# Hybrid-head step: first weight tiles in three pieces, squares into free PSUM columns, output in three parts

## The diff under test

- The first two weight tiles come in three pieces (k tiles 0-1, 2-3, 4-7) instead of two, and x2 and x3 are loaded between the second and the third. `small` is issued from ScalarE's queue. ScalarE, VectorE and PE take the pieces in the new order.
- The sums of squares of the last two columns (`stat` 2) go into unused columns of the bank of ka1's third chunk, so none of the three waits for an evacuation; qa0 and the first chunk of xb0 swap their slots.
- The subtraction `wl` of xb0's tile moves from GpSimd to VectorE, behind `xo`; ScalarE's rounding of that tile is placed ahead of its table load.
- At the end ScalarE squares y from PSUM and VectorE evacuates with the post-norm weight after it. The scale and the residual are done in three parts of 3, 3 and 2 tiles, all on VectorE, each stored on its own.

```diff
 MIX_TILES = [slice(0, 2), slice(2, 6), slice(6, 8)]
+Y_PARTS = [slice(0, 3), slice(3, 6), slice(6, 8)]
 MIX = ["ga0", "ga1", "gb0", "gb1", "gb2", "gb3", "gc0", "gc1"]
...
 RING_W, RING_F, RING_C = 3, 3, 3
-CUT = 2
-SQUARES = [(0,), (1,), (2, 3), (4, 5), (6,), (7,)]
+PIECES = [slice(0, 2), slice(2, 4), slice(4, KT)]
+SQUARES = {2: (0,), 3: (1,), 4: (2, 3), 5: (4, 5), 6: (6,), 7: (7,)}
 W_SLOT = [t if t <= RING_W else (t - 1) % RING_W for t in range(NT)]
...
 STAT_COLS = [slice(0, 512), slice(512, S), slice(S, TW)]
-FIRST_SLOTS = {("stat", 0): 6, ("stat", 1): 7, ("stat", 2): 6,
+FIRST_SLOTS = {("stat", 0): 6, ("stat", 1): 7, ("stat", 2): 3,
                ("big", "ka0", 0): 0, ("big", "ka0", 1): 1, ("big", "ka0", 2): 2,
                ("big", "ka1", 0): 4, ("big", "ka1", 1): 5, ("big", "ka1", 2): 3}
-NEXT_SLOTS = {("own", "qa0"): 7, ("big", "xb0", 0): 6}
+NEXT_SLOTS = {("own", "qa0"): 6, ("big", "xb0", 0): 7}
...
 BANK = {j: SLOT_BANK[s] for j, s in SLOT.items()}
+USE_NO["stat", 2], USE_NO["big", "ka1", 2] = 0, 1
...
+        def sums(c):
+            n = STAT_COLS[c].stop - STAT_COLS[c].start
+            j = ("stat", c)
+            return ps[:, BANK[j], CW:CW + n] if c == 2 else bank(j, n)
         def banks(job):
...
-            def load_part(t, cols, done):
-                sync.dma_start(wraw[t][:, cols, :], a["w_in"][COL[W_ORDER[t]] // P][:, cols, :]).then_inc(done, 16)
+            def load_piece(t, i):
+                sync.dma_start(wraw[t][:, PIECES[i], :], a["w_in"][COL[W_ORDER[t]] // P][:, PIECES[i], :]).then_inc(w_piece[t][i], 16)
...
-            load_part(0, slice(0, CUT), w_head[0])
-            sync.dma_start(small[:], a["small"]).then_inc(small_in, 16)
+            load_piece(0, 0)
             load_x(0)
-            load_part(1, slice(0, CUT), w_head[1])
+            load_piece(1, 0)
             load_x(1)
-            for t in range(2):
-                load_part(t, slice(CUT, KT), w_in[t])
-            for k in range(2, KT):
+            load_piece(0, 1)
+            load_piece(1, 1)
+            load_x(2)
+            load_x(3)
+            load_piece(0, 2)
+            load_piece(1, 2)
+            for k in range(4, KT):
                 load_x(k)
...
                 if kind == "yend":
-                    for i in range(2):
-                        sync.wait_ge(y_done[i], 1)
-                        half = slice(i * KT // 2, (i + 1) * KT // 2)
-                        sync.dma_start(o["y"][:, half, :], yg[:, half, :]).then_inc(y_out, 16)
+                    for i, part in enumerate(Y_PARTS):
+                        sync.wait_ge(y_done, i + 1)
+                        sync.dma_start(o["y"][:, part, :], yg[:, part, :]).then_inc(y_out, 16)
             for i in range(4):
...
             sync.wait_ge(misc_out, 16 * 3)
-            sync.wait_ge(y_out, 16 * 2)
+            sync.wait_ge(y_out, 16 * len(Y_PARTS))
...
             def split_w(t):
-                pool.wait_ge(wh_done, BIG_NO[W_ORDER[t]] + 1)
+                pool.wait_ge(wh_done, BIG_NO[W_ORDER[t]] - 1)
                 i = W_SLOT[t]
...
-            split_w(3)
             for kind, arg in STEPS:
...
                     gather(arg + 2)
-                if kind == "yend":
-                    half = slice(KT // 2, KT)
-                    pool.wait_ge(y_scaled, 1)
-                    pool.wait_ge(x_own_in, 16)
-                    pool.tensor_tensor(yg[:, half, :], yg[:, half, :], x_own[:, half, :], ALU.add).then_inc(y_done[1], 1)
...
-            def split_head(t):
-                act.wait_ge(w_head[t], 16)
-                act.activation(wh[t][:, 0:CUT, :], wraw[t][:, 0:CUT, :], ACT.Copy).then_inc(wh_head, 1)
-            def split_rest(t):
-                act.wait_ge(w_in[t], 16)
-                act.activation(wh[t][:, CUT:KT, :], wraw[t][:, CUT:KT, :], ACT.Copy).then_inc(wh_done, 1)
-            split_head(0)
+            def split_piece(t, i):
+                act.wait_ge(w_piece[t][i], 16)
+                act.activation(wh[t][:, PIECES[i], :], wraw[t][:, PIECES[i], :], ACT.Copy).then_inc(wh_piece, 1)
+            act.dma_start(small[:], a["small"]).then_inc(small_in, 16)
+            split_piece(0, 0)
             act.wait_ge(small_in, 16)
             high(0)
-            split_head(1)
+            split_piece(1, 0)
             high(1)
-            split_rest(0)
-            split_rest(1)
+            split_piece(0, 1)
+            split_piece(1, 1)
             for k in range(2, KT):
+                if k == 4:
+                    split_piece(0, 2)
+                    split_piece(1, 2)
                 high(k)
-                for i in SQUARES[k - 2]:
+                for i in SQUARES[k]:
                     square(i)
+            split_w(3)
             act.wait_ge(setup_done, 1)
             link(act.activation(gs[:], eps[:], ACT.Sqrt))
-            split_w(3)
             for c, cols in enumerate(STAT_COLS):
...
                 job_complete(act, j)
-                act.activation(rstd[:, cols], bank(j, cols.stop - cols.start), ACT.Sqrt, bias=eps[:, 0:1], scale=1.0 / D)\
+                act.activation(rstd[:, cols], sums(c), ACT.Sqrt, bias=eps[:, 0:1], scale=1.0 / D)\
                     .then_inc(slot_read[SLOT[j]], 1)
...
                 if kind == "y":
-                    evacuated(act, ("y", arg))
-                    act.activation(ysq[:, arg, :], yg[:, arg, :], ACT.Square).then_inc(ysq_done, 1)
-                    act.activation(yg[:, arg, :], yg[:, arg, :], ACT.Copy, scale=small[:, G_POST + arg:G_POST + arg + 1])\
-                        .then_inc(yg_done, 1)
+                    job_complete(act, ("y", arg))
+                    act.activation(ysq[:, arg, :], bank(("y", arg), OW), ACT.Square).then_inc(ysq_done, 1)
                 if kind == "ystat":
...
-            def low_head(t):
-                dve.wait_ge(wh_head, t + 1)
-                low(wl[t][:, 0:CUT, :], wraw[t][:, 0:CUT, :], wh[t][:, 0:CUT, :], wl_head)
-            def low_rest(t):
-                dve.wait_ge(wh_done, t + 1)
-                low(wl[t][:, CUT:KT, :], wraw[t][:, CUT:KT, :], wh[t][:, CUT:KT, :], wl_first)
+            def low_piece(t, i):
+                dve.wait_ge(wh_piece, 2 * i + t + 1)
+                low(wl[t][:, PIECES[i], :], wraw[t][:, PIECES[i], :], wh[t][:, PIECES[i], :], wl_piece)
...
-            low_head(0)
-            low_head(1)
+            low_piece(0, 0)
+            low_piece(1, 0)
             low_x(0)
             low_x(1)
-            low_rest(0)
-            low_rest(1)
+            low_piece(0, 1)
+            low_piece(1, 1)
             link(dve.tensor_tensor(lamp[:], lams[:, 0:2, :], lams[:, 2:4, :], ALU.mult))
...
             for k in range(2, KT):
+                if k == 4:
+                    low_piece(0, 2)
+                    low_piece(1, 2)
                 low_x(k)
-                for i in SQUARES[k - 2]:
+                for i in SQUARES[k]:
                     if i:
...
                 .then_inc(xo_done, 1)
+            dve.wait_ge(wh_done, 1)
+            low(wl[3][:], wraw[3][:], wh[3][:], wl_first)
             dve.wait_ge(page_in, 16)
...
-                dve.wait_ge(ysq_done, n + 1)
                 if n == 0:
...
                     j = ("y", arg)
-                    job_complete(dve, j)
-                    dve.tensor_copy(yg[:, arg, :], bank(j, OW)).then_inc(slot_read[SLOT[j]], 1)
-                    if arg >= 1:
-                        sum_squares(arg - 1)
+                    dve.wait_ge(ysq_done, arg + 1)
+                    dve.tensor_scalar(yg[:, arg, :], bank(j, OW), small[:, G_POST + arg:G_POST + arg + 1], None, ALU.mult)\
+                        .then_inc(slot_read[SLOT[j]], 1)
+                    if arg < KT - 1:
+                        sum_squares(arg)
                 if kind == "yend":
                     evacuated(dve, ("ystat", 0))
-                    dve.wait_ge(yg_done, KT)
+                    for n in range(KT - 4, KT):
+                        evacuated(dve, ("y", n))
                     link(dve.reciprocal(yrs[:], yrs[:]))
-                    n = KT // 2
-                    wide = yrs[:].unsqueeze(1).to_broadcast([P, n, OW])
-                    dve.tensor_tensor(yg[:, n:KT, :], yg[:, n:KT, :], wide, ALU.mult).then_inc(y_scaled, 1)
-                    link(dve.tensor_tensor(yg[:, 0:n, :], yg[:, 0:n, :], wide, ALU.mult))
-                    dve.wait_ge(x_own_in, 16)
-                    dve.tensor_tensor(yg[:, 0:n, :], yg[:, 0:n, :], x_own[:, 0:n, :], ALU.add).then_inc(y_done[0], 1)
+                    for part in Y_PARTS:
+                        n = part.stop - part.start
+                        link(dve.tensor_tensor(yg[:, part, :], yg[:, part, :], yrs[:].unsqueeze(1).to_broadcast([P, n, OW]), ALU.mult))
+                        dve.tensor_tensor(yg[:, part, :], yg[:, part, :], x_own[:, part, :], ALU.add).then_inc(y_done, 1)
...
-                j, cols = ("stat", c), STAT_COLS[c]
-                slot_free(pe, j)
```

(22 more changed lines are left out.)

## The program it belongs to

```python
def rms_norm(x, g):
    xf = x.astype(jnp.float32)
    y = xf * lax.rsqrt(jnp.mean(xf * xf, axis=-1, keepdims=True) + RMS_EPS)
    return (y * g.astype(jnp.float32)).astype(x.dtype)

def project(x, ln_pre, w_in):
    u = rms_norm(x, ln_pre) @ w_in
    offsets = [int(o) for o in np.cumsum(SPLIT_SIZES)[:-1]]
    return jnp.split(u, offsets, axis=-1)
...
def merge_branches(x, a_core, b_core, c_core, ga, gb, gc, lam_init, subln_g, w_out, ln_post):
    n, t = x.shape[:2]
    a = (rms_norm(a_core, subln_g) * (1.0 - lam_init)).reshape(n, t, W_A) * jax.nn.silu(ga)
    b = b_core * jax.nn.silu(gb)
    c = c_core.reshape(n, t, W_C) * jax.nn.silu(gc)
    y = jnp.concatenate([a, b, c], axis=-1) @ w_out
    return x + rms_norm(y, ln_post)
...
        qa, ka, va, ga, xb, gb, qc, kc, vc, gc = project(hp, ln_pre[l], w_in[l])
        va4 = heads(va, DV_A)
        a_core = diff_attn_prompt(heads_qk(qa), heads_qk(ka), va4, lam)
        xcv, conv_new = causal_conv(xb, jnp.zeros((bp, CONV_W - 1, D_LRU), xb.dtype), conv_w[l], conv_b[l])
        b_core, h_last = rg_lru(xcv, jnp.zeros((bp, D_LRU), xb.dtype), w_rgate[l], b_rgate[l],
                                w_igate[l], b_igate[l], lru_lambda[l])
        kc4, vc4 = heads(kc, DH_C), heads(vc, DH_C)
        c_core = dilated_prompt(heads(qc, DH_C), kc4, vc4)
        hp = merge_branches(hp, a_core, b_core, c_core, ga, gb, gc, lam_init, subln_g[l], w_out[l], ln_post[l])
```

## Baseline

| before | value |
| --- | --- |
| measured, median of 3 | 262.17 us (260.48 to 262.97) |
| the profiled execution: its time, its span | 261.27 us, 259.5 us (core 1) |
| spans of the eight cores | 256.5 to 259.5 us, granted clocks 0.981 to 0.992 |
| busy over the span | PE 94%, DVE 67%, ACT 46%, POOL 18% |
| chain that ended last | PE 82%, DVE 7%, DMA 5%, ACT 2% |
| granted clock in 12-16, 16-20, 20-24, 24-28 us | 1.00, 0.67, 0.90, 1.00 |
| DVE busy in 20-24, 24-28, 28-32, 32-36 us, of 4 | 3.96, 3.90, 3.93, 4.00 |
| adding one tile of squares, 128x1026 (DVE) | 1.22 to 1.23 us, the last one 3.43 us |
| `wl` of the second parts, 128x768 (DVE) | 1.92 us for the two |
| `xo`, 128x1040 (DVE) | 1.23 us |
| transfers of x, 513 KB each; DMA rate 16-28 us | 323 to 345 GB/s |
| the two stores of y, 260 KB each | 2.3 us median from issue to landing |

### Profiler output for the unedited kernel

One profiled execution on the slowest core, in us unless ns is written; L12 is line 12 of the kernel. 1 busy time (PEld: TensorE's weight loads), 2 busy tenths in 40 slices (PEclk: granted clock), 3 DMA queues, 4 the chain that ended last, 5 costly groups with the idle time before them and its releaser, 6 DMA issues.

```text
span 259.5 us, 4185 instructions; the slowest of 8 cores (256.5 to 259.5 us)
## 1 busy us (share of the span) xinstructions
PE 245.0 (94%) x1637; PEld 223.3 (86%) x1637; DVE 174.2 (67%) x311; ACT 119.8 (46%) x166; POOL 46.0 (18%) x31
## 2 busy tenths in 40 slices
PE   8859999999999999999999999999999999999960
PEld 8849969789979789999979898997899996999960
DVE  1459989999659099665799387794539653673234
ACT  2569925340533708500607667436801608752430
POOL 0000030310415230240714030000715100000002
PEclk9988999999999999999999999999999999999995
DMA  5999916432070427276451501510471930099202
GB/s 150 278 323 328 258 38 205 126 98 85 3 237 5 162 77 161 98 208 194 132 198 54 181 10 11 150 24 3 160 219 31 235 99 0 2 271 314 89 0 82
DMA packets 12579, 34.37 MB, mean 132 GB/s; under 512 B 2320, under 2 KB 4496, under 8 KB 12560
## 3 DMA queue, kind: packets, MB, share of 16 engines
q1 hardware_dynamic: 10256, 25.72, 33.8%
q0 software_dynamic: 2304, 8.39, 11.1%
HBM read 33.02 MB, written 1.08 MB: 131 GB/s over the span
## 4 chain that ended last, share of the span: by engine, by line
PE 82%; DVE 7%; DMA 5%; ACT 2%; issue 1%; SPq 1%; DVEq 0%
PE ps L1144 15%; PE ps L1145 15%; PE ps L1146 15%; PE ps L1220 8%; PE ps L1170 6%; PE ps L1264 5%; PE ps L1285 5%; DMA xraw<-in_xT 5%; PE ps L1238 4%; PE ps L1255 4%; DVE sq L733 4%; DVE xl L728 2%; PE ps L1312 2%; ACT xh L576 1%; PE ps L1154 1%
## 5 line engine op out<-in xcount | busy, mean ns | idle before, releaser
L1144 PE MATMUL ps<-xh,wh 128*128 128x342 f32 x216 | 71.1, 329 | 0.0
L1145 PE MATMUL ps<-xl,wh 128*128 128x342 f32 x216 | 69.0, 319 | 0.0
L1146 PE MATMUL ps<-xh,wl 128*128 128x342 f32 x216 | 68.9, 319 | 0.0
L1144 PEld LDWEIGHTS ps<-xh,wh 128*128 128x128 f32 x216 | 40.6, 188 | 5.3 <-issue 5.3
L1145 PEld LDWEIGHTS ps<-xl,wh 128*128 128x128 f32 x216 | 40.7, 188 | 0.2 <-issue 0.2
L1146 PEld LDWEIGHTS ps<-xh,wl 128*128 128x128 f32 x216 | 40.7, 188 | 0.0
L523 POOL TENSOR_TENSOR wl<-wraw,wh 128x1024 fp32r<-128x1024 f32 x9 | 23.0, 2557 | 83.4 <-ACT wh L568 83.4
L626 ACT ACTIVATE E<-E,negmax 128x1024 f32<-128x1024 f32 x12 | 13.8, 1150 | 31.6 <-DVE negmax L838 31.6
L1220 PE MATMUL ps<-xo,wraw 128*128 128x130 f32 x192 | 23.7, 276 | 0.7 <-ACT rstd L604 0.7
L1220 PEld LDWEIGHTS ps<-xo,wraw 128*128 128x128 f32 x192 | 22.8, 190 | 1.3 <-issue 1.1
L568 ACT ACTIVATE wh<-wraw 128x1024 fp32r<-128x1024 f32 x9 | 9.5, 1052 | 28.3 <-DMA wraw<-in_w_in 28.3
(11 more groups left out here) (202 smaller groups left out, 418.5 us busy)
## 6 DMA issues: line engine op xcount, KB each, us to landing
wraw<-in_w_in SPq DMA_DIRECT2D x21, 512.0 KB, 5.1
xraw<-in_xT SPq DMA_DIRECT2D x8, 513.0 KB, 13.0
wo_raw<-in_w_out SPq DMA_DIRECT2D x8, 512.0 KB, 10.4
wraw<-in_w_in SPq DMA_DIRECT2D x2, 384.0 KB, 9.0
x_own<-in_x_own SPq DMA_DIRECT2D x1, 520.0 KB, 18.4
out_y<-yg SPq DMA_DIRECT2D x2, 260.0 KB, 2.3
av<-in_c_restart SPq DMA_DIRECT2D x1, 513.0 KB, 5.6
wraw_first<-in_w_in SPq DMA_DIRECT2D x1, 512.0 KB, 20.4
```

Of the source, the lines that this page charges most:

```text
L1144: pe.matmul(out, wh[i][:, k, :], xh[:, k, cols], start=start, stop=False)
L1145: pe.matmul(out, wh[i][:, k, :], xl[:, k, cols], start=False, stop=False)
L1146: return pe.matmul(out, wl[i][:, k, :], xh[:, k, cols], start=False, stop=stop)
```

## Measured

The edit saved 1.3% of the run time.

The changed kernel took 258.49 us (median of 4, 257.41 to 258.58) against 262.25 us: ratio 0.9874, 95% interval 0.9828 to 0.992. In a later comparison it took 258.51 us against 261.27 us, ratio 0.9903 (0.9869 to 0.9937). So it is about 1 to 1.3% faster, near the 259.0 us of the prediction. A few executions are clearly longer, with the cores of one die at a lower granted clock (one of the eight of the later comparison took 289.26 us), and are left out of all ratios and means of spans. The profiled execution took 258.58 us, its slowest core, 3, spans 256.8 us.

The account below looks back on a forecast made before the run. The middle was taken as bound by PE, the head's end as set by VectorE. Scores 1.7 us earlier and a tail 1.4 us shorter gave 262.2 - 1.7 - 1.4 = 259.1 us; predicted 259.0 us, range 257.4 to 260.7.

Parts of the forecast that it names:

- The last add of squares 2.2 us shorter: Head, VectorE: the last add, 3.43 us beside GpSimd's subtraction, takes 1.23 us like the others; VectorE's own subtraction costs 1.25 us.
- The sum of squares: Head, VectorE: the sum is ready near 34.1 us, 2.3 us earlier, and PE's products end about there.
- x2 about 1.6 us earlier: Head, loads: x2 lands about 1.6 us earlier, PE's 2.98 us gap shrinks to about 1.4 us, the clock should hold.
- VectorE sets the end of the head: Head: VectorE is full from 20 us on, so the gain from earlier x2 is mostly lost.
- The statistics without a wait: Head, PE: statistics go without a wait, worth 0.9 us; VectorE's first reciprocal comes only about 1.6 us earlier.
- Scores 1.7 us earlier: End of the head: scores come about 1.7 us earlier, not 3.2, and PE idles some 1.4 us ahead of them.
- The risk that the clock falls behind the new idle time: Ahead of the scores: clock loss some 1.6 us, with x loads 2 us slower 263 us; slower by over 1% 0.03.
- Tail, 1.4 us: End of the kernel: squaring from PSUM, residual in six short VectorE operations and a smaller last store gain about 1.4 us together.
- Copy and add out of the path: Tail: squaring from PSUM takes copy and add out of the path; the last statistics come about 0.7 us earlier.
- The residual: Tail: the residual add, 1.66 us beside GpSimd, becomes six short operations on VectorE ending about 0.5 us earlier in all.
- the last store: Tail: the last store is half as large, worth 0.5 us more.

## Review

### Why the prediction was right, and where it was not

The main cause of the gain is two shares of about equal size. One is GpSimd out of VectorE's way in the head: beside GpSimd's subtraction `wl` of xb0's tile, one VectorE instruction took 3.4 instead of 1.2 us. With that subtraction alone moved to VectorE no VectorE instruction was stretched, and the mean of the core spans fell from 258.50 to 257.34 us. The other is the shorter end: with it alone the mean fell to 257.35 us, and the metric from 262.44 to 261.07 us. The load order (x2 and x3 ahead of the last weight pieces) adds less, 0.56 us when done alone on another chip (258.11 to 257.55 us), and the same 0.56 us between two nearly complete kernels on the first chip (255.93 us with x2 and x3 late, 255.37 us with them early and only the slots as before). These three sum to 1.16 + 1.15 + 0.56 = 2.9 us of the 3.1 us that the whole change takes off the mean span (258.11 to 255.01 us); the new slots add nothing. `small` on ScalarE's queue and the earlier rounding on ScalarE were not tried alone.

In the metric, the slowest core, the parts are less clear than in the mean. Its ratios are 0.9989 (0.9945 to 1.0033) for the subtraction alone, 0.9983 (0.9952 to 1.0013) for the load order alone and 0.9959 (0.9922 to 0.9995) for the end alone: only the last can be told from no change.

- **Forecast of the time.** 259.0 us was said, 258.49 us measured.
- **The last add of squares 2.2 us shorter without GpSimd beside it, against 1.25 us more for VectorE's own subtraction.** Right in size: last add 3.43 us before, 1.22 us after; the moved subtraction took 1.22 us. It was read from one core; on three of eight cores of before the collision fell on `xo` (3.40 us) and the last add was short, so the cost was there on all of them, but at another place. The sum of squares was said to be ready 2.3 us earlier and came 1.6 us earlier on the mean of eight cores; on those three cores the gain came behind it (last add to scores 14.05 to 13.02 us), while on the other five that stretch grew from 12.64 to 13.0 us.
- **x2 about 1.6 us earlier, with 1.4 us of PE's gap ahead of it left and the clock held.** The average is near it (14.43 to 12.43 us, 2.0 us). The gap is gone: no core idles ahead of x2, and one 0.2 us ahead of x3. The clock is at full speed behind x2, but on three of eight cores it was down to between 0.63 and 0.83 in 8-12 us, behind 1.8 to 3.0 us of idle time ahead of the first product. The gap of 2.98 us and the fall of the clock behind it, from which the prediction started, were those of one core; the others of that execution idled 0 to 1.6 us at full clock. It was not said that x2's place in the order matters as a guard for the unlucky core: with x2 and x3 late and all else changed, a core that idled 2.20 us for x2 ended its products 1.8 us after VectorE's sum. That kernel took 260.33 us; that such cores made its time is argued, not shown, as the slowest core of its trace idled nothing ahead of x2 and lost clock behind the idle time ahead of the scores instead (0.62 in 48-52 us).
- **VectorE sets the end of the head, so the earlier x is mostly lost.** Right on the average: of the 2.0 us by which x2 came earlier, 0.56 us were kept. The sum of the prediction had no term for them. The bytes ahead of x4 are the same, and x4 is rounded from 18.67 us, before from 18.65.
- **The statistics without a wait, worth 0.9 us on PE, cancelled by VectorE.** Right. From the first statistics to the next product (qa0) it went from 2.97 to 2.06 us. With the old slots put back into the changed kernel the time from the last add to the scores was the same 13.02 us on most cores, as the idle time ahead of the scores fell from 1.0 to 0.1 us on average.
- **Scores 1.7 us earlier, with about 1.4 us of new idle time.** On the mean of eight cores 47.12 to 45.44 us, 1.7 us; the idle time was 1.0 us. On the slowest cores it was 2.6 us (48.97 to 46.35). The agreement at 1.7 us is in part luck: it was worked out from one core, where GpSimd hit the last add, and left out that the load order is worth something and that three cores gain at another place.
- **The risk that the clock falls behind the new idle time (1.6 us).** It is real and was not in the likely case: behind 1.0 us of idle time it fell on two of eight cores of the first trace, and these needed 203.2 us from the scores to the last statistics, where four of the others had 201.7 (of the last two, one waited 1.1 us for GpSimd later on and had 203.2 as well, one had 202.4). One of the two was the slowest core of that execution. In a second trace of the same kernel it fell on none of the eight. Nor was this idle time new on every core: in the trace of the kernel before, the three cores where GpSimd hit `xo` idled 0.97 to 1.0 us ahead of the scores, and one of them lost its clock behind it (0.57 in 48-52 us, 203.9 us against 202.4). What decides it is open.
- **Tail, 1.4 us.** Near as a sum, 1.55 us on the slowest cores, and in part by luck, as its terms were muddled: the 0.7, 0.5 and 0.5 us that it named make 1.7. Copy and add out of the path: from the last product to the statistics of the last tile's squares 1.03 to 0.35 us, 0.7 us as said. The residual: the adds end 0.5 us earlier counted from the last product (5.86 to 5.33 us); but reciprocal and the six operations, 4.05 us, are no shorter than reciprocal, scale and residual add before, 4.00 us, so that 0.5 us is what the 0.7 left, and no gain of its own. The term that was mis-sized is the last store: from the last add to the end of the span 3.30 us before, 2.28 after, 1.0 us and not 0.5. Together 9.16 to 7.61 us on the slowest cores, and 1.2 to 1.3 us on average with the tail alone.

Still open: how much of the metric is the load order's. Done alone it gave a ratio of 0.9983 (0.9952 to 1.0013). Between the two nearly complete kernels on one chip it was 1.5 us by the medians (260.33 to 258.79), ratios 0.994 (0.9904 to 0.9975) and 0.988 (0.9839 to 0.9921), whose intervals overlap. That it counts only where GpSimd's collision doesn't hide it would fit these times, but not the mean spans, where it is 0.56 us with the collision and without.

### What to carry to other kernels

Where two engines run elementwise work side by side, look for the one instruction that takes three times what its sisters take, on every core, as the collision may sit on another instruction there; moving the work onto the blocked engine can pay, here 1.2 us bought 2.2. When the metric is the slowest of eight cores, take the wait that you want to remove from all cores: what is 3 us on one was 0 to 1.6 us on the rest. A wait taken off PE ahead of a step that another engine gates only moves, and idle time of 1 us on a busy PE can cost 1.5 us more in clock.

### What was not expected of the hardware

- VectorE's instructions of 3.4 us, which GpSimd's had begun just ahead of, end 1.1 us after GpSimd's end: 32.89 to 36.32 beside GpSimd's 32.80 to 35.23 us, and 32.03 to 35.43 beside 31.41 to 34.34 us.
- Behind 1.0 us of idle PE the clock fell on two cores (0.57 in 48-52 us on one, 0.88 in 44-48 and 0.70 in 48-52 us on the other), and not on fourteen others with the same idle time in two traces of one kernel. In the kernel before it fell on one of three such cores (0.57), and in the changed kernel with x2 and x3 late on one of eight (0.62).
- From the last add's end to the end of the span three stores of 195, 195 and 130 KB take 2.28 us, two of 260 KB issued together 3.30 us.
